# The decode samples' rows of a projection: fp32r matmuls on split weights against fp32 matmuls on four column strips of TensorE

**Profile.** One profiled execution on the slowest core, in us unless ns is written; L12 is line 12 of the kernel. 1 busy time (PEld: TensorE's weight loads), 2 busy tenths in 40 slices (PEclk: granted clock), 3 DMA queues, 4 the chain that ended last, 5 costly groups with the idle time before them and its releaser, 6 DMA issues.

```text
span 2106.8 us, 44745 instructions
## 1 busy us (share of the span) xinstructions
PE 2068.2 (98%) x17325; PEld 2013.2 (96%) x17325; DVE 1617.6 (77%) x2141; ACT 1079.7 (51%) x1962; POOL 588.7 (28%) x630
## 2 busy tenths in 40 slices
PE   7999999999999999999999899999999999999998
PEld 7999999999999999999999767899999999999998
DVE  4888888888745788878878687778888888875544
ACT  4655555455544665555554456555555455554332
POOL 1001232222210254737557202620122322321000
PEclk8999999999999999999999999999999999999999
DMA  6226777788998632352633786122677778899664
GB/s 198 87 90 160 208 181 213 193 200 207 304 293 262 201 122 81 112 178 93 196 126 133 232 240 213 46 91 75 171 182 207 195 197 213 189 300 293 193 210 141
DMA packets 264340, 380.67 MB, mean 181 GB/s; under 512 B 23383, under 2 KB 161271, under 8 KB 262310
## 3 DMA queue, kind: packets, MB, share of 16 engines
q1 hardware_dynamic: 227542, 281.35, 41.0%
q0 software_dynamic: 31376, 92.79, 20.3%
q10 hardware_dynamic: 5288, 4.68, 0.7%
HBM read 303.02 MB, written 172.30 MB: 226 GB/s over the span
## 4 chain that ended last, share of the span: by engine, by line
PE 81%; DVE 12%; ACT 3%; DMA 2%; issue 1%; SPq 1%; POOL 0%; ACTq 0%; DVEq 0%; POOLq 0%
PE ps L1285 42%; PE ps L1388 20%; DVE ring L2023 2%; PE ps L2597 2%; PE ps L2599 2%; PE ps L2600 2%; PE ps L2851 2%; PE ps L2914 1%; PE ps L2950 1%; DVE hs L2369 1%; DVE hs L2372 1%; PE ps L2929 1%; PE ps L445 1%; ACT ring L2018 1%; PE ps L887 1%
## 5 line engine op out<-in xcount | busy, mean ns | idle before, releaser
L1285 PE MATMUL ps<-hT,w 128*128 128x258 f32 x2752 | 458.6, 283 | 0.5 <-DVE ua L1518 0.5
L1285 PEld LDWEIGHTS ps<-hT,w 128*128 128x128 f32 x2752 | 384.8, 190 | 1.2 <-issue 0.6
L1285 PE MATMUL ps<-lT,w 128*128 128x258 f32 x1376 | 276.5, 282 | 0.0
L1285 PE MATMUL ps<-hB,w 128*128 128x258 f32 x1344 | 229.5, 282 | 0.0
L1285 PEld LDWEIGHTS ps<-lT,w 128*128 128x128 f32 x1376 | 213.3, 190 | 0.0
L1388 PE MATMUL ps<-gdh,wda 128*128 128x258 f32 x1184 | 198.8, 283 | 0.0
L1388 PE MATMUL ps<-gdh,wdb 128*128 128x258 f32 x1152 | 193.5, 284 | 0.4 <-DVE x L1620 0.4
L1285 PEld LDWEIGHTS ps<-hB,w 128*128 128x128 f32 x1344 | 191.0, 190 | 0.0
L1388 PEld LDWEIGHTS ps<-gdh,wda 128*128 128x128 f32 x1184 | 166.8, 190 | 0.3
L1388 PEld LDWEIGHTS ps<-gdh,wdb 128*128 128x128 f32 x1152 | 161.7, 190 | 1.2 <-issue 0.6
L1639 POOL DMA_DIRECT2D wsum<-in_w_down x44 | 24.0, 552 | 487.0 <-DMA stage<-in_w_up 417.6
(11 more groups left out here) (413 smaller groups left out, 5622.6 us busy)
## 6 DMA issues: line engine op xcount, KB each, us to landing
stage<-in_w_up SPq DMA_DIRECT2D x176, 256.0 KB, 3.5
wsum<-in_w_down POOLq DMA_DIRECT2D x132, 256.0 KB, 5.3
gs<-cb SPq DMA_DIRECT2D x44, 516.0 KB, 6.7
stage<-wsum SPq DMA_DIRECT2D x88, 256.0 KB, 3.1
tsum<-gs POOLq DMA_DIRECT2D x66, 258.0 KB, 7.7
tsum<-gneg POOLq DMA_DIRECT2D x66, 258.0 KB, 8.2
stage<-in_w_down SPq DMA_DIRECT2D x58, 256.0 KB, 3.2
kvs<-stage SPq DMA_DIRECT2D x24, 512.0 KB, 4.3
```

The costliest lines, as they stand in the source:

```text
L1285: mm = pe.matmul(ps[:, bank + c, 0:HB], w, m[:, c * HB:(c + 1) * HB], start=(first and i == 0), stop=(i == len(parts) - 1), skip_group_che ...
```

**Starting point.**

| what | value |
|---|---|
| median time of 3 runs | 2108.93 us |
| the profiled execution's own time | 2108.59 us |
| its span | 2106.8 us |
| TensorE matmul busy, whole span | 2068.2 us (98%), 17325 matmuls |
| VectorE / ScalarE / GpSimd busy | 1617.6 (77%) / 1079.7 (51%) / 588.7 us (28%) |
| chain that ended last, by engine | PE 81%, DVE 12%, ACT 3%, DMA 2% |
| L2616, the samples' matmuls in the projection | 288 matmuls, in calls of 8, first at 773.2 us, last at 1165.7 us |
| granted TensorE clock, 760 to 1060 us | 1.00 |

**Computes.**

```python
def shared_kv(x, pos, g_kv, w_kv, k_gain):
    kv = jnp.einsum('btd,de->bte', rms_norm(x, g_kv), w_kv)      # 1024 -> 2 * 1536
    kv = kv.reshape(B, T, 2, N_GROUPS, HEADS_PER_GROUP, HEAD_DIM)
    k = rotary(rms_norm(kv[:, :, 0], k_gain), pos)
    return k, kv[:, :, 1]

def project_q(x, pos, g, w_q, q_gain):
    q = jnp.einsum('btd,de->bte', rms_norm(x, g), w_q)           # 1024 -> 1536
    q = q.reshape(B, T, N_GROUPS, HEADS_PER_GROUP, HEAD_DIM)
    return rotary(rms_norm(q, q_gain), pos) * (HEAD_DIM ** -0.5)
```

**Patch.** The sample rows are no longer split. A call (`strip_products`) is 4 matmuls in plain fp32 on the unsplit weights, contraction block k on column strip k of TensorE (32 stationary columns, of which 8 hold samples), each strip adding up its own part in PSUM partitions 32k to 32k+31. When a step's calls are done, ScalarE copies the bank (128x512) to SBUF, and four small matmuls against a 128x8 matrix of ones on every eighth diagonal (`fold`) add the four strips; VectorE copies the result out in four pieces of 8x128. Three of the four calls now come together in front of T2 (behind B21 in step 0), the B11 call stays behind T3 of the step before; the fold sits inside T3. The difference that VectorE writes over B11's weights (T1 of a later step) waits for that call (`samples_begun`).

```diff
-XS = 32 + NS
+XS = 32
...
             v.wait_ge(*scaled_by(n, other))
+            if n and t == "T1":
+                v.wait_ge(*samples_begun(n))
             nc.vector.tensor_tensor(raw(n, t), raw(n, one), raw(n, two), ALU.subtract).then_inc(pj_t, 1)
...
             sp.wait_ge(xq_l, xth("S3", KH - 1))
-            sp.wait_ge(pj_xs, 6)
+            sp.wait_ge(pj_xs, 3)
+            sp.wait_ge(pj_xh, 2)
...
                     sp.wait_ge(pj_l, nth(n, "T3"))
+                    sp.wait_ge(*samples_done(n))
                     pj_load(sp, n + 1, "B12")
...
-        def act_sample_low(act, n):
-            act.wait_ge(pj_ss, n + 3)
-            row_free(act, n, "S")
-            wait(act, pj_k, 2 * n)
-            nc.scalar.activation(knS[:, :], ps[32:XS, 6 + n % 2, :], ACT.Copy).then_inc(pj_k, 1)
+        def samples_done(n):
+            return (pj_ss, 3 * n + 3)
+
+        def samples_folded(n):
+            return (pj_ss, 3 * n + 4)
+
+        def samples_begun(n):
+            return (pj_ss, 3 * n + 2)
+
+        def kept_strips(n):
+            return xb12[:, 0:QW] if n == LASTP else strips[:, :]
+
+        def act_strips(act, n):
+            act.wait_ge(*samples_done(n))
+            if n == LASTP:
+                act.wait_ge(pj_l, nth(n, "T3"))
+            nc.scalar.activation(kept_strips(n), ps[:, 6 + n % 2, :], ACT.Copy).then_inc(pj_xh, 1)
...
                     act_hi(act, n, "B21")
-                    act_sample_low(act, n - 1)
                     act_hi(act, n, "T3")
+                    act_strips(act, n)
...
-        def dve_sample_add(v, n):
-            v.wait_ge(pj_k, 2 * n + 1)
-            nc.vector.tensor_tensor(knS[:, :], knS[:, :], ps[0:NS, 6 + n % 2, :], ALU.add).then_inc(pj_k, 1)
+        def dve_sample_rows(v, n):
+            v.wait_ge(*samples_folded(n))
+            row_free(v, n, "S")
+            for q in range(4):
+                ins = nc.vector.tensor_copy(knS[:, q * P:(q + 1) * P], ps[32 * q:32 * q + NS, 6 + n % 2, q * P:(q + 1) * P])
+            ins.then_inc(pj_k, 1)
...
-            nc.vector.tensor_tensor(xtmp[:, :, :], x[:, 0:KH, T:N], x[:, KH:KC, T:N], ALU.add).then_inc(pj_xs, 1)
+            nc.vector.tensor_tensor(xs12[:, :, 0:NS], x[:, 0:KH, T:N], x[:, KH:KC, T:N], ALU.add).then_inc(pj_xs, 1)
+            nc.vector.tensor_reduce(fold[:, :], ident[:, :].rearrange("p (b s) -> p s b", s=NS), AX.X, ALU.add).then_inc(pj_xs, 1)
             dve_x_los("S2")
             dve_lo(v, 0, "T2")
-            v.wait_ge(pj_xh, 2)
-            nc.vector.tensor_tensor(xs[:, KH:KC, 32:XS], x[:, 0:KH, T:N], xs[:, KH:KC, 0:NS].bitcast(F32),
-                                    ALU.subtract).then_inc(pj_xs, 1)
-            v.wait_ge(pj_xh, 3)
-            nc.vector.tensor_tensor(xs12[:, :, 32:XS], xtmp[:, :, :], xs12[:, :, 0:NS].bitcast(F32),
-                                    ALU.subtract).then_inc(pj_xs, 1)
             dve_lo(v, 0, "B21")
...
-            def samples(n, b):
-
-                rows = {"B11": xs[:, 0:KH, :], "B21": xs[:, KH:KC, :], "T3": xs[:, 0:KH, :], "B22": xs12[:, :, :]}[b]
-                h, first = (0 if b in ("B11", "B21") else 1), b in ("B11", "T3")
-                w = wslot(n, b)
-                pe.wait_ge(pj_l, nth(n, b))
-                if b == "B11" and n:
-                    pe.wait_ge(*((pj_k, 2 * n - 2) if n > 1 else (pj_s, 2)))
+            def strip_products(n, b, rows, h, moving):
+                for k in range(KH):
+                    mm = pe.matmul(ps[32 * k:32 * k + XS, 6 + n % 2, h * CW:(h + 1) * CW], rows[:, k, :],
+                                   moving[:, k * CW:(k + 1) * CW], start=(b == "B11"), stop=(b in ("B21", "B22")),
+                                   tile_position=(0, 32 * k), skip_group_check=True)
+                return mm
+
+            def samples_first(n):
+
                 if n == 0:
-                    pe.wait_ge(pj_xs, {"B11": 3, "B21": 5, "T3": 3, "B22": 6}[b])
-                for k in range(KH):
-                    for i in range(2):
-                        mm = pe.matmul(ps[0:XS, 6 + n % 2, h * CW:(h + 1) * CW], rows[:, k, :], w[:, i, k * CW:(k + 1) * CW],
-                                       start=(b == "B11" and k == 0 and i == 0), stop=(not first and k == KH - 1 and i == 1),
-                                       skip_group_check=True)
-                if b == "B22":
-                    mm.then_inc(pj_ss, 1)
-                return mm
+                    pe.wait_ge(pj_xh, 1)
+                    pe.wait_ge(pj_l, nth(0, "B11"))
+                    w = wslot(0, "B11")
+                    strip_products(0, "B11", xs[:, 0:KH, :], 0, w[:, 0, :].bitcast(F32))
+                    mm = strip_products(0, "low", xs[:, 0:KH, :], 0, w[:, 1, :].bitcast(F32))
+                else:
+                    pe.wait_ge(*scaled_by(n, "B11"))
+                    pe.wait_ge(*((pj_k, n - 1) if n > 1 else (pj_s, 2)))
+                    mm = strip_products(n, "B11", xs[:, 0:KH, :], 0, raw(n, "B11"))
+                mm.then_inc(pj_ss, 1)
+
+            def samples(n):
+                if n == 0:
+                    pe.wait_ge(pj_xh, 2)
+                    pe.wait_ge(pj_xs, 4)
+                pe.wait_ge(*scaled_by(n, "B21"))
+                pe.wait_ge(*weights_summed(n, "T3"))
+                strip_products(n, "B21", xs[:, KH:KC, :], 0, raw(n, "B21"))
+                strip_products(n, "T3", xs[:, 0:KH, :], 1, raw(n, "T3"))
+                strip_products(n, "B22", xs12, 1, raw(n, "B22")).then_inc(pj_ss, 1)
+
+            def fold_samples(n):
+                pe.wait_ge(pj_xh, 2 + n + 1)
+                for q in range(4):
+                    mm = pe.matmul(ps[32 * q:32 * q + NS, 6 + n % 2, q * P:(q + 1) * P], fold[:, :],
+                                   kept_strips(n)[:, q * P:(q + 1) * P], start=True, stop=True, tile_position=(0, 32 * q),
+                                   skip_group_check=True)
+                mm.then_inc(pj_ss, 1)
 
             pe.wait_ge(f_xa, 6 * KH + 1)
             product(0, "B11")
             pe.wait_ge(f_xa, 7 * KH)
             for c in range(2):
                 pe.matmul(ps[:, 2 + c, :], xq["A11"][0][:, 0, 0:P], pre0[:, 0, 0:QW], start=True, stop=True)
-            samples(0, "B11").then_inc(pj_ss, 1)
+            samples_first(0)
...
                     nm.then_inc(pj_ss, 1)
+                if n:
+                    samples(n)
                 pe.wait_ge(pj_cp, 5 * n + 1)
                 product(n, "T2")
-                samples(n, "B21")
                 product(n, "B21")
-                samples(n, "T3")
+                if n == 0:
+                    samples(n)
                 pe.wait_ge(pj_cp, 5 * n + 2)
-                product(n, "T3")
+                product(n, "T3", third=lambda: fold_samples(n))
                 if n < LASTP:
-                    samples(n + 1, "B11")
+                    samples_first(n + 1)
                     pe.wait_ge(pj_cp, 5 * n + 3)
                     product(n + 1, "B11")
-                    samples(n, "B22")
...
                     product(n, "T4", third=lambda: pe_first_turn(pe, 1))
-                    samples(n, "B22")
                     pe.wait_ge(pj_cs, 2 * n + 1)
                     product(n, "B22")
```

**Effect.** New time over old: 1.0057, so slower.

The change made the kernel slower: 2119.28 us (median of 4 runs, 2116.24 to 2124.72) against 2107.59 us for the kernel before in the same rounds; the ratio is 1.0057 (95% interval 1.0044 to 1.0069). The profiled run is the slowest of the four, 2124.72 us, so its differences are read as places, and the medians as sizes.

The account below looks back on a forecast made before the run. The prediction took TensorE to set two stretches, with VectorE and ScalarE keeping their length elsewhere. Stalls and copies of +4.5 us and gains of -9 us summed to -4.5 us: 2104.5 us, between 2089 and 2112 us.

Parts of the forecast that it names:

- the new wait: VectorE's difference waiting for the B11 call behind T3: 1.4 us of stall in each of two steps, some 1.5 us in step 0.
- the two stretches that TensorE sets gain 3.5 us each: 892 to 948 and 1024 to 1080 us: five calls of 0.93 us each become 1.15 us, gaining 3.5 us per stretch.
- TensorE's saving: Projection steps: cheaper calls and fold save TensorE 2.6 us a step, 23 us in nine steps, if TensorE alone set the time.
- most of the saving would be hidden: At 795 to 892, 948 to 1023 and 1080 to 1155 us VectorE and ScalarE keep their length, hiding TensorE's gain.
- The four copies: VectorE's four small copies replacing the 0.67 us addition: perhaps 0.15 us more.
- The way to the other side: B11 wait holds VectorE 3 us or more in step 0 and every k step: 2113 us; slower by over 0.2% given 0.20.

**Why the prediction was wrong.**

The forecast was 2104.5 us, 0.2% faster, with a range up to 2112 us; the change measured 2119.28 us against 2107.59 us. Below, steps 0, 3 and 6 of the projection are its q steps and 1, 4 and 7 its k steps; a "c12 sum" is VectorE's addition that takes the block c12 of a step's result out of PSUM, once a step.

- **The main cause is the new wait, and the forecast put it mostly in the wrong steps and too small.** VectorE's difference of weight blocks overwrites the B11 weights that the unsplit sample products now read, so it must wait for their call, which stands behind the T3 product of the step before. The forecast priced this at 1.4 us in each of two k steps and 1.5 us in step 0, 4.3 us in all. The trace after has no such wait in the k steps: in step 4 VectorE, late itself by then, came to the difference at 985.41 us, when the call of 984.49 us (0.55 us long) was done. It has 3.3, 3.6 and 3.6 us in the three q steps, 10.5 us. The wait put alone into the kernel before, with its split matmuls untouched, gave 2120.45 us, ratio 1.0057 (1.0041 to 1.0074); the whole change has the same ratio, 1.0057 (1.0044 to 1.0069). That the two agree so closely is in part luck, as the change also has TensorE's shorter calls and the other losses named below. With the call moved in front of T3 (below, the early call), so that it is done before the difference is due, the changed kernel took 2111.29 us, ratio 1.001 (1.0001 to 1.002).
- **The failing step is "the two stretches that TensorE sets gain 3.5 us each", which puts the new wait at nothing in steps 3 and 6.** These steps end the two stretches. TensorE was full there, but VectorE's difference in step 3 ran at 931.66 us, more than 3 us before the end of T3 (the sample call behind it started at 935.01 us), and VectorE had only 1.8 us to spare: that is what it waited at its next c12 sum. The new wait of 3.6 us used this up and put VectorE's chain in front. In the profiled runs the c12 sum of step 3 came 7.0 us later than before (955.46 against 948.42 us); 5.0 us of that stood there already in step 2, most of it from the wait in step 0, and 2.1 us came in the stretch itself, where 3.5 us of gain had been forecast. In the second stretch 6.5 us more were lost by step 6.
- **TensorE's saving was half of the forecast.** It was put at 2.6 us a step, from a row of "x8" matmuls of 512 columns in 0.95 us. Those were four matmuls: the kernel issues four there, and a plain fp32 matmul is drawn as two instructions. Four of 256 columns take about 0.5 us and not 0.25 us; the change's calls and fold measured 2.3 us a step against 3.7 us, 1.4 us less, some 12.5 us in nine steps. The Trainium skill, "FP8 and Floating Point Precision", section "TensorE Precision Notes", gives true fp32 four passes through the array; the trace doesn't show passes one by one, only the two instructions and these times.
- **The forecast had no term for the three calls in front of T2.** They need T3's weights early. In step 6 TensorE stood 2.5 us for them in the change and 2.7 us with the early call; with the calls behind T2 it didn't. In the whole time this is small: 2109.76 us, ratio 0.9999 (0.9988 to 1.0009), which the intervals don't separate from the early call alone.
- **That most of the saving would be hidden was right, and not strong enough.** With half of the samples' matmuls left out of the kernel before, an estimated 17 us less for TensorE, the kernel took 2112.82 us, ratio 1.002 (1.001 to 1.003). VectorE has its own pace of about 46.1 us from the q step's c12 sum to the k step's: 46.1 us after the change and 46.0 us with the wait alone in step 3, and in the kernel before 46.1 us from step 0 to step 1, but only 44.45 us from step 3 to step 4, where VectorE had first waited 1.8 us. Ending that wait costs VectorE time in turn, since some of its operations on two SBUF inputs run long right behind a sum that doesn't wait: 2.52 us after against 1.22 us before for the same 128x1024 subtraction in step 3, while GpSimd was at work (955.62 to 958.03 us) on the piece that VectorE had just normalized. The kernel before has the same in step 4, where its sum doesn't wait: 2.54 us. The Trainium skill, "SBUF — State Buffer", section "Who interferes with whom", says that a VectorE instruction with two SBUF inputs contends with a GpSimd instruction that reads SBUF; the doubled time agrees with it, though no run here took GpSimd's work away to show it.
- **The four copies were under-priced, and this mattered little.** They take 1.10 us from start to next start, where the addition took 0.60 us: 0.5 us a step, not 0.15 us. From the q step's sum to the k step's it can't be seen, 46.06 us with the copies in the change against 46.04 us without them in the kernel with the wait alone. A single copy of 0.67 us, out of a fold on one column strip, didn't help: the changed kernel took 2129.03 us with it. That fold took 0.97 us instead of 0.34 us ahead of the B11 call, and most of the loss was not explained.
- **The way to the other side was named rightly, at about a third of its size.** It said that a wait of 3 us or more in step 0 and every k step, passed on to TensorE, would bring 2113 us, 4 us more than before. Waits of that size came in step 0 and the other q steps, and the loss was 11.7 us.

What stays open is how the early call's kernel comes out even with before although TensorE has less to do, loss by loss, and why the kernel with half of the samples' matmuls is slower than before rather than even with it.

**What to carry to other kernels.**

When a change makes an engine read the original of a buffer instead of a private copy, look up when the next writer of that buffer ran in every kind of step, not in the one where the chain of waits is tight: as a first estimate the new edge costs the distance from that write to the end of the new read, less only the slack that the writer's engine has (here 12.9 us of waits, put in alone, cost 11.8 us). Put such a read as early as its inputs allow; moving one call ahead of one product gave back some 9 of 11.7 us here. And before paying for TensorE time, take some of it away in a trial run: with an estimated 17 us less for TensorE in this stage the kernel took 2112.82 us against 2108.57 us, and at the end of the first stretch that TensorE sets, VectorE had been only 1.8 us from being late itself.

**What the runs showed of the hardware.**

A pause of TensorE can be paid twice. In the kernel before, about 13 matmuls came 0.21 us apart instead of 0.12 us behind a pause of 2.6 us (at 1157 us). The changed kernel with the B11 call in front of T3 had this behind a pause of 2.7 us, and the kernel before with half of the samples' matmuls had it behind three pauses of 4.6, 6.9 and 4.6 us, about 56 matmuls in all. That last kernel had the granted clock at 0.57 on average, between its levels of 1.2 and 2.4 GHz, in three stretches of 8 us (904 to 912, 1041 to 1049 and 1160 to 1168 us). A kernel with less work for TensorE can so run part of it at not much over half speed. Whether it happens doesn't follow from the length of the pause alone: in the change, the matmuls behind a pause of 2.5 us at 817 us stayed 0.12 us apart, and those behind one of 1.9 us at 993 us did not. At 0.09 us each the some 43 more slow matmuls of the kernel with half of the samples' matmuls come to an estimated 4 us, about the size of that kernel's loss; that they are its cause isn't shown.

Column strips do run side by side in plain fp32: four fold matmuls of 128 columns took 0.34 us on four strips and 0.97 us on one.
